# VectorE sums the squares ahead of the products with ones, and adds the attention's mask to the scores

### What does this kernel compute?

```python
def rms_norm_2(x, g):
    r = lax.rsqrt(jnp.mean(xf * xf, axis=-1, keepdims=True) + NORM_EPS)
    return xf * r * g

def layer_norm(x, g, b):
    mu = jnp.mean(xf, axis=-1, keepdims=True)
    xc = xf - mu
    r = lax.rsqrt(jnp.mean(xc * xc, axis=-1, keepdims=True) + NORM_EPS)
    return xc * r * g + b

def hybrid_layer(x, ...):
    h = rms_norm_2(x, norm1_g)
    proj = h @ w_in                         # q, k, v, index heads, a, c, gates
    # attention: each query keeps its top 64 keys (causal), 8 heads of 128
    y_attn = dsa_attention(q, k, v, iq, ik, iw) @ w_attn_out
    a = causal_dwconv(a_val * sigmoid(a_gate), conf_conv_w) + conf_conv_b   # 31 taps
    y_conf = silu(layer_norm(a, conf_ln_g, conf_ln_b)) @ w_conf_out
    y_sc = (c_b * causal_dwconv(c_c * c_x, sc_conv_w)) @ w_sc_out
    merged = gates[0] * y_conf + gates[1] * y_attn + gates[2] * y_sc
    x = x + merged @ w_o
    u = causal_dwconv(rms_norm_2(x, norm2_g) @ w_up, ffn_conv_w) + ffn_conv_b
    return x + (silu(u_gate) * u_val) @ w_down
```

### What does the change do?

The products with ones that summed tiles 1 to 6 of the squares are left out for three of the four norms of x: VectorE adds those tiles to tile 0, behind its adds of the output tiles, and two products (tile 0 and tile 7) remain. For the layer norm VectorE folds the 8 tiles of sums and the 8 tiles of squares into one each, and one product each remains; these stand behind slot at0 instead of in slot g5. The identity product with the mask is left out: VectorE adds the mask to the scores from PSUM into SBUF, and the maximum and the exponential read the SBUF tile. ScalarE takes a square root of a constant ahead of the squares of each norm of x.

```diff
-            def norm_sum(w, t):
-                pe.wait_ge(x_squared, 8 * w + t + 1)
-                mm = pe.matmul(bank[NORM_BANK][:, 0:S_LAT], ones[:, :], aside[:, t, :], start=(t == 0), stop=(t == 7))
-                if t == 7:
-                    mm.then_inc(norm_full, 1)
+            def norm_sum(w):
+                for t in range(8) if w == 0 else (0, 7):
+                    if w and t == 0:
+                        pe.wait_ge(squares_added, w)
+                    else:
+                        pe.wait_ge(x_squared, 8 * w + t + 1)
+                    mm = pe.matmul(bank[NORM_BANK][:, 0:S_LAT], ones[:, :], aside[:, t, :], start=(t == 0), stop=(t == 7))
+                mm.then_inc(norm_full, 1)
...
                     if s == 0:
                         pe.wait_ge(turned_kept, 8 * l + 8)
                         pe.wait_ge(rel_ready, 16 * l + 16)
-                        pe.wait_ge(masked, l + 1)
                     if s >= 2:
-                        pe.wait_ge(s_exp, e0 + N_U * l + s - 1)
-                    pe.matmul(S[s % 2][:, 0:n], qT[:, head, i * P:(i + 1) * P], kT[:, head // 4, 0:n], start=True, stop=False)
-                    pe.matmul(S[s % 2][:, 0:n], ident[:, :], mask[:, i, 0:n], start=False, stop=True).then_inc(s_full, 1)
+                        pe.wait_ge(s_max, m0 + N_U * l + s - 1)
+                    pe.matmul(S[s % 2][:, 0:n], qT[:, head, i * P:(i + 1) * P], kT[:, head // 4, 0:n], start=True, stop=True)\
+                        .then_inc(s_full, 1)
...
             def norm_of_conf(l):
-                pe.wait_ge(convolved, l + 1)
+
                 pe.wait_ge(o_kept, ok0 + N_U * l + N_U)
-                for f in range(KT):
-                    pe.matmul(bank[4][:, 0:S_LAT], ones[:, :], conf[:, f, :], start=(f == 0), stop=(f == KT - 1))
-                for f in range(KT):
-                    pe.wait_ge(conf_squared, KT * l + f + 1)
-                    mm = pe.matmul(bank[5][:, 0:S_LAT], ones[:, :], conf_sq[:, f, :], start=(f == 0), stop=(f == KT - 1))
-                mm.then_inc(ln_full, 1)
+                pe.wait_ge(conf_summed, 2 * l + 1)
+                pe.matmul(bank[4][:, 0:S_LAT], ones[:, :], weighed[:, 0, 0:S_LAT], start=True, stop=True)
+                pe.wait_ge(conf_summed, 2 * l + 2)
+                pe.matmul(bank[5][:, 0:S_LAT], ones[:, :], conf_sq[:, 0, :], start=True, stop=True).then_inc(ln_full, 1)
...
-                        if j == 1:
-                            for t in range(4):
-                                norm_sum(1 + 2 * l, t)
-                        if j == 2:
-                            norm_sum(1 + 2 * l, 4)
-                for t in range(5, 8):
-                    norm_sum(1 + 2 * l, t)
+                norm_sum(1 + 2 * l)
...
-                        if s == ("g", 5) and j == 0:
-                            norm_of_conf(l)
...
                 for c in range(2):
                     products(l, ("at", c), oT)
+                    if c == 0:
+                        norm_of_conf(l)
...
             def squares(w, tiles):
+                act.activation(stats[:, 1, 50 + w:51 + w], eps_col[:, :], ACT.Sqrt)
                 for t in tiles:
...
-                    if s >= 2:
-                        act.wait_ge(t_full, t0 + N_U * l + s - 1)
-                    act.activation(probs[:, s % 2, 0:n], S[s % 2][:, 0:n], ACT.Exp, bias=col[:, 0, s % 4:s % 4 + 1],
+                    act.activation(probs[:, s % 2, 0:n], probs[:, s % 2, 0:n], ACT.Exp, bias=col[:, 0, s % 4:s % 4 + 1],
...
             def add_tiles(l, kind):
+                w = 2 * l + (2 if kind == "dn" else 1)
                 for t in range(8):
                     dve.wait_ge(tile_full, tile_at(l, kind, t))
                     dve.tensor_tensor(xT[:, t, :], bank[O_BANKS[t]][:, 0:S_LAT], xT[:, t, :], ALU.add)\
                         .then_inc(x_added, 1)
+                    if t >= 2:
+                        dve.wait_ge(x_squared, 8 * w + t)
+                        dve.drain()
+                        ins = dve.tensor_tensor(aside[:, 0, :], aside[:, 0, :], aside[:, t - 1, :], ALU.add)
+                ins.then_inc(squares_added, 1)
...
                     dve.wait_ge(s_full, s0 + N_U * l + s + 1)
-                    dve.tensor_reduce(col[:, 1, s % 4:s % 4 + 1], S[s % 2][:, 0:n], AX, ALU.max)
+                    if s >= 2:
+                        dve.wait_ge(t_full, t0 + N_U * l + s - 1)
+                    dve.tensor_tensor(probs[:, s % 2, 0:n], S[s % 2][:, 0:n], mask[:, units[s][1], 0:n], ALU.add)
+                    dve.drain()
+                    dve.tensor_reduce(col[:, 1, s % 4:s % 4 + 1], probs[:, s % 2, 0:n], AX, ALU.max)
...
             def norm_of_conf(l):
+                both = weighed[:, :, :].rearrange("p b (f t) -> p (b f) t", f=2)
+                dve.tensor_tensor(both, conf[:, 0:4, :], conf[:, 4:8, :], ALU.add)
+                dve.drain()
+                dve.tensor_tensor(both[:, 0:2, :], both[:, 0:2, :], both[:, 2:4, :], ALU.add)
+                dve.drain()
+                dve.tensor_tensor(both[:, 0, :], both[:, 0, :], both[:, 1, :], ALU.add).then_inc(conf_summed, 1)
+                dve.wait_ge(conf_squared, KT * l + KT)
+                for n in (4, 2, 1):
+                    ins = dve.tensor_tensor(conf_sq[:, 0:n, :], conf_sq[:, 0:n, :], conf_sq[:, n:2 * n, :], ALU.add)
+                    if n > 1:
+                        dve.drain()
+                ins.then_inc(conf_summed, 1)
```

More of the change, by code:

```diff
@@ L2305, in hybrid_layers @@
         turned_full, turned_kept = sig("turned_full"), sig("turned_kept")
-        idx_full, rel_ready, rel_used, masked = [sig(n) for n in ("idx_full", "rel_ready", "rel_used", "masked")]
+        idx_full, rel_ready, rel_used = [sig(n) for n in ("idx_full", "rel_ready", "rel_used")]
         steps_of = (scores_ready, max_ready, probs_ready, turned_ready, probsT_ready, pv_ready, head_stored)
@@ L2315, in hybrid_layers @@
         x_turned, x_added, x_squared = sig("x_turned"), sig("x_added"), sig("x_squared")
+        squares_added, conf_summed = sig("squares_added"), sig("conf_summed")
         norm_full, norm_root, h_ready = sig("norm_full"), sig("norm_root"), sig("h_ready")
@@ L2451, in turn_x @@
                     mm.then_inc(x_turned, 1)
-                for t in range(KT):
-                    norm_sum(0, t)
+                norm_sum(0)
             def token_products(l, s):
@@ L2602, in down_products @@
                                 mm.then_inc(tile_full, 1)
[L2603 to L2607, removed]
                     else:
@@ L2620, in down_products @@
                 if l == 0:
-                    for t in range(5, 8):
-                        norm_sum(2, t)
+                    norm_sum(2)
             turn_x()
@@ L2906, in select @@
                 for i in range(LT):
-                    ins = dve.tensor_tensor(mask[:, i, :], mask[:, i, :], causal[:, i, :], ALU.add)
-                ins.then_inc(masked, 1)
+                    dve.tensor_tensor(mask[:, i, :], mask[:, i, :], causal[:, i, :], ALU.add)
+                dve.drain()
             def tap(l, k):
```

### What does the profiler show before the change?

How to read it: one execution, slowest core, us unless ns; L and a number is a source line. 1 busy time by engine, 2 the same in 40 slices (tenths; PEclk the granted TensorE clock), 3 DMA queues, 4 the chain that set the end, 5 groups by cost and what they waited for, 6 DMA issues and landing times.

```text
span 2670.3 us, 29317 instructions
## 1 busy us (share of the span) xinstructions
PE 2436.0 (91%) x11558; PEld 1624.6 (61%) x11558; DVE 839.9 (31%) x2101; ACT 461.4 (17%) x981; POOL 114.0 (4%) x172
## 2 busy tenths in 40 slices
PE   6999999599974887977599999999999999999999
PEld 4565654334322453322258888888885888888884
DVE  1255321411003542100216773122201677312220
ACT  2133331211102231100102121011100112201110
POOL 0000000000001000000000004000000000400000
PEclk7999999799997997999899999999999999999999
DMA  8403289489994525999734334444443433444442
GB/s 263 128 32 110 86 297 338 155 297 371 373 393 168 179 89 187 374 385 384 275 124 133 127 137 147 144 139 145 136 165 124 146 127 127 142 145 139 142 150 102
DMA packets 298199, 509.03 MB, mean 191 GB/s; under 512 B 24752, under 2 KB 117552, under 8 KB 298064
## 3 DMA queue, kind: packets, MB, share of 16 engines
q1 hardware_dynamic: 283232, 474.32, 51.1%
q0 software_dynamic: 4832, 16.91, 2.0%
q10 hardware_dynamic: 10000, 15.93, 1.7%
HBM read 492.32 MB, written 14.81 MB: 190 GB/s over the span
## 4 chain that ended last, share of the span: by engine, by line
PE 80%; SPq 9%; DVE 4%; DMA 3%; issue 2%; DVEq 1%; ACT 1%; ACTq 0%; POOL 0%; POOLq 0%
PE bank L2479 34%; SPq L554 9%; PE bank L2465 5%; PE bank L669 4%; PE bank L1464 3%; PE bank L1474 3%; PE bank L2599 3%; PE bank L2614 3%; PE bank L1851 2%; PE bank L703 2%; PE bank L283 2%; PE bank L1953 2%; PE bank L679 1%; DMA ring<-in_ada_w 1%; DMA ring<-in_exp_w 1%
## 5 line engine op out<-in xcount | busy, mean ns | idle before, releaser
L2479 PE MATMUL bank<-hT,ring 128*128 128x256 f32 x3456 | 761.6, 381 | 7.1 <-DVE hT L2805 7.1
L2479 PEld LDWEIGHTS bank<-hT,ring 128*128 128x128 f32 x3456 | 653.8, 191 | 97.5 <-issue 10.5
L2920 DVE SCALAR_TENSOR_TENSOR y_conf<-y_glu,s_cw,y_conf 128x256 f32<-128x256 f32 x480 | 195.0, 479 | 0.8
L669 PE MATMUL bank<-extra,hT 128*64 128x512 f32 x544 | 133.4, 635 | 24.2 <-DMA extra<-in_exp_w 17.8
L841 DVE TENSOR_TENSOR hidA<-sgT,bank 128x256 f32<-128x256 f32 x32 | 13.5, 421 | 430.0 <-ACT sgT L795 275.6
L3002 DVE SCALAR_TENSOR_TENSOR y_conf<-bank,s_fw,y_conf 128x255 f32<-128x255 f32 (+1 forms) x176 | 72.7, 476 | 214.5 <-ACT y_conf L2748 212.9
L669 PE MATMUL bank<-ring,hT 128*64 128x512 f32 x480 | 112.9, 613 | 17.3 <-DMA ring<-in_exp_w 17.3
L2465 PE MATMUL bank<-ring,hT 128*128 128x512 f32 (+1 forms) x320 | 120.6, 540 | 7.0 <-DVE hT L2805 7.0
L669 PEld LDWEIGHTS bank<-extra,hT 128*64 128x64 f32 x544 | 40.4, 145 | 100.7 <-issue 95.5
L1464 PE MATMUL bank<-ring,hT 128*128 128x384 f32 (+2 forms) x256 | 98.3, 527 | 3.2 <-DVEq L136 3.2
L2465 PEld LDWEIGHTS bank<-ring,hT 128*128 128x128 f32 x320 | 57.2, 194 | 71.0 <-issue 69.2
(11 more groups left out here) (469 smaller groups left out, 2740.8 us busy)
## 6 DMA issues: line engine op xcount, KB each, us to landing
extra<-in_exp_w SPq DMA_DIRECT2D x96, 1024.0 KB, 16.1
ring<-in_exp_w SPq DMA_DIRECT2D x96, 1024.0 KB, 15.0
ring<-in_ada_w SPq DMA_DIRECT2D x24, 2048.0 KB, 8.3
ring<-in_w_in SPq DMA_DIRECT2D x24, 2048.0 KB, 7.7
ring<-in_w_up SPq DMA_DIRECT2D x44, 1024.0 KB, 6.7
ring<-in_w_in SPq DMA_DIRECT2D x32, 1024.0 KB, 7.7
ring<-in_w_down SPq DMA_DIRECT2D x8, 2048.0 KB, 8.1
moe_y<-ye ACTq DMA_DIRECT2D x72, 128.0 KB
```

The lines of the kernel that those rows point to most:

```text
L669: mm = pe.matmul(bank[2][SA * a:SA * a + SA, :], hg[:, e % 2, kk, 0:SA], w[a][:, k, :], start=(kk == 0), stop=(kk == KT - 1))
L2479: mm = pe.matmul(b, w[:, k, j * P:(j + 1) * P], moving(k), start=(k == 0), stop=(k == KT - 1))
L2920: ins = dve.scalar_tensor_tensor(conf[:, f, :], src, cw[:, f, k:k + 1], conf[:, f, :], ALU.mult, ALU.add)
```

### How long did it take before?

| | before |
|---|---|
| time, median of 3 runs | 2669.42 us (2667.31 to 2671.93) |
| time of the profiled execution, and its span | 2672.06 us, 2670.3 us |
| PE busy in the span | 2436.0 us (91%) |
| DVE busy | 839.9 us (31%) |
| ACT busy | 461.4 us (17%) |
| chain that ended last: share of PE | 80% |
| mean granted clock of TensorE | 0.961 |

### What was expected?

TensorE was taken to bound the second block. Layer norm 12.1, mask 10.4, norms 6.5 and early root 1 us sum to 30 us saved, giving 2639.5 us, between 2635 and 2650; chance of faster by over 0.2% 0.94.

### Faster or slower?

The edit saved 1.0% of the run time.

The changed kernel took 2641.85 us (median of 4 runs, 2638.56 to 2646.22) against 2668.78 us for the kernel before (median of 4). The ratio is 0.9896, with a 95% interval of 0.9884 to 0.9909: 24 to 31 us less. The profiled execution took 2640.43 us; its span was 2638.7 us.

A forecast was written before the change was run, and what follows sets the result against it.

The forecast's parts named there:

- TensorE is the limit, and a product of 256 columns is worth 0.43 us: Second block: TensorE waits only behind norms of x, 14.1 us in all, so each 256-wide product taken out saves 0.43 us.
- The layer norm: 12.1 us: Layer norm keeps 2 of 16 products with ones; 28 fewer over both layers save 12.1 us.
- the narrowest: Layer norm behind at0: a 14 us slot for about 11 us of statistics, scaling and merging before sc0 wants its banks.
- The mask: 10.4 us: Attention: 32 mask products taken out, half 256 wide and half 128 wide at half the time, save 10.4 us.
- Five of six products in three norms, the sixth lying in a wait: 6.5 us: Three norms of x: five of six removed products stood ahead of the last tile's result, 6.5 us; the sixth lay in its shadow.
- The early square root, less VectorE's last add: 0.3 us for each norm, 1 us in all: Norms of x: a 1.28 us table load comes early, VectorE's last add takes most back; 0.3 us each, 1 us in all.
- VectorE keeps up: Attention: VectorE's added work leaves about 1.2 us of its 2.77 us wait in each two-step slot, so TensorE should not wait.
- the way in which the gain could have been lost: Attention: VectorE falls behind, each of 32 steps holds TensorE about 1 us, 30 us given back, about 2671 us.

### Why was the prediction right, and where it was off?

The main cause of the gain is TensorE's own time for the products that were taken out. The forecast was 2639.5 us, between 2635 and 2650; measured were 2641.85 us, against 2668.78 before. With the whole change kept, but TensorE's products filled up again by repeats that alter nothing, the kernel took 2669.9 us, and the kernel before 2671.25 beside it (ratio 0.9991, 0.9982 to 1.0001): the gain was gone. In the traces the second block took 1349.2 us before, 1318.9 after, and 1348.7 with the products filled up again.

Point by point:

- *TensorE is the limit, and a product of 256 columns is worth 0.43 us.* Right. Filling the layer norm's 14 products of a layer back in lengthened their stage by 6.05 us, 0.432 us each. At a granted clock of 1.00 (2.4 GHz) that is about 1,037 cycles, four for a column. The Trainium skill, page "FP8 and Floating Point Precision", section "TensorE Precision Notes", says that true FP32 takes four passes through the array; the trace agrees.
- *The layer norm: 12.1 us.* Right: 2 × 6.05 us. With its products put back alone in the old slot the kernel took 2656.3 us, and the first layer's stages moved by +6.82 and −0.86 us, the products' own time. The later place cost nothing. It had been forecast as the narrowest: 14 us of room for about 11 us of VectorE's work. VectorE was done 4.2 us before TensorE wanted the banks. VectorE's sums ahead of it took 8.9 us where 6 were forecast, and 33 us of idle time followed them.
- *The mask: 10.4 us.* Right: with as many products filled in again, the attention's stages grew by 5.40 and 4.95 us. With the mask put back alone the kernel took 2651.6 us, and the first layer's attention stage was 5.40 us longer.
- *Five of six products in three norms, the sixth lying in a wait: 6.5 us.* Right: with all six filled in again the three stages grew by 2.16, 2.15 and 2.15 us, five times 0.43 each.
- *The early square root, less VectorE's last add: 0.3 us for each norm, 1 us in all.* This is the term that was mis-sized. It measured 0.03 us for a norm, 0.1 us in all. The forecast left 0.3 us between what the early load gives and what the add takes back. Taking the load out of the way is worth 0.52 us by itself, and the add takes 0.49 back, because a product of 0.43 us follows it too: TensorE could not sum tile 0 until VectorE had finished it, and only then tile 7. From the last tile's add to the next slot's first product it took 5.15 us in the kernel before, 5.12 in the changed one, 5.15 in the changed one without the early root, and 4.63 with a third product in place of VectorE's last add.
- *VectorE keeps up.* Right: about 1.2 us of its wait for the scores should be left in a slot of two attention steps. 1.39 us were left in the slot that the forecast was read from, and 0.68 us in the slot with the least. TensorE never waited there. With VectorE's new add done five times, 3.4 us more for a slot, the kernel took 2668.3 us. So the way in which the gain could have been lost is real. It came as 13 waits of TensorE, 20.1 us in all, and a lower granted clock behind them (0.54 behind one of 2.27 us), not as 32 waits of about 1 us. How much more VectorE could take before TensorE waits was not measured.

The terms as measured are 12.1 us for the layer norm, 10.35 for the mask and 6.55 for the three norms with their early root (2.19, 2.18 and 2.18 us between the traces before and after), 29.0 in all. The traces differ by 30.3 us in the second block. Nearly all of the rest, 1.24 us, lies in its first norm, where the change takes nothing from TensorE: the same 16 records of products with ones took 4.80 us before and 3.62 after, at granted clocks of 0.75 and 1.00. The early root is the one thing that the change brings to this stage, and it is not the cause: without it the stage took 10.50 us, as with it, and in four other kernels that have it the stage took 10.35 to 11.43 us. The medians differ by 26.9 us, with an interval of 24 to 31. The traces show one run each, and both lie on the side that makes the difference larger: the traced run of the kernel before took 2672.06 us, 3.3 above its median, and that of the changed kernel 2640.43, 1.4 below. Runs of the changed kernel lie between 2638.6 and 2646.2 us; what sets one apart from another was not shown.

### What carries over to other kernels?

Where an engine is busy without a gap, an instruction taken off it is worth its full duration (here 0.43 us for each product), and a small sum over tiles is better done on an idle engine ahead of a single product with ones. Before moving work, count the receiving engine's idle time in each period of the loop, not its share of the span: VectorE was busy 31% of the span, but had 2.8 us free in a slot of 16. At the tail, where the consumer waits for the last tile, the sum should end one tile earlier: a further product, done while TensorE would wait anyway, was free there, and an add on VectorE cost 0.49 us. Taking a table load out of the way pays only if nothing else of the same length stands beside it.

### What did the runs show of the hardware?

VectorE's sums of tiles for the layer norm took 8.9 us (1605.66 to 1614.58) where 6 had been estimated, while GpSimd did its own work on SBUF (from 1605.74). The groups of VectorE with their shapes, in 1600 to 1665 us after the change (xcount | busy us, mean ns | idle before):

```profile
L2954 DVE TENSOR_TENSOR gateb<-gateb 128x512 f32<-128x512 f32 x1 | 1.4, 1373 | 0.1
...
L2956 DVE TENSOR_TENSOR gateb<-gateb 128x256 f32<-128x256 f32 x1 | 1.1, 1109 | 0.1
L2966 DVE TENSOR_TENSOR y_root<-y_mean 128x256 f32<-128x256 f32 x1 | 0.4, 426 | 0.1
```

The 256-wide operation took 1109 ns beside GpSimd's instructions of 1.3 to 1.8 us, and 426 ns with GpSimd at rest. The last of these rows is also an instruction of the kernel before, where GpSimd was busy beside it (from 1634.07), and there it took 0.86 us:

```profile
1634.76 0.86 DVE L2955 TENSOR_TENSOR y_root<-y_mean 128x256 f32<-128x256 f32 x1
```

The slower sums cost nothing here, since 33 us of idle time followed them. The Trainium skill, page "SBUF — State Buffer", section "Who interferes with whom", says that VectorE and GpSimd share a pair of ports, and that a VectorE instruction with two inputs in SBUF contends with a GpSimd instruction that reads SBUF; these durations agree.

TensorE's clock behind a wait of 3 us was not the same each time. In the kernel with a third product in the norms and in the changed one it waited 3.00 us behind the same norm, the one of slot dn; the next 3.4 us had a granted clock of 1.00 in the first and 0.59 in the second:

```profile
1986.39:1989.79 3.40, 3.40 (x8) 1.60 (x9) 2.62 (x7) 0.00 (x0) 0.00 (x0) 1.00 0.70 265
```

```profile
1984.77:1988.17 3.40, 3.40 (x5) 1.51 (x6) 2.62 (x7) 0.00 (x0) 0.00 (x0) 0.59 0.53 197
```

The stage that follows took 301.20 and 302.90 us. The two kernels also differ ahead of it: the changed one had waited 1.03 us a little earlier, the other had not. But at the two other norms, with the same difference, the clocks were 0.57 and 0.58 with the third product and 0.51 and 0.62 in the changed kernel. What decides it was not tried. Such steps of 1 to 2 us are larger than the whole term of the early root, so that term can be judged only from the rows between add and product.
